# The levels of a decayed recurrence multiplied in tiles of 32 keys, in four column groups of the array

## The diff under test

Steps 0 to 4 take 32 keys with the 16 wanted of 32 queries (step 1: 32 columns), four times for each piece, with the keys' rows in four column groups of the array; their products fill half a bank (step 1: one bank instead of two). Step 5 takes 32 keys by 32 queries, twice for each piece. Step 6 stays. The collecting tile for the masked levels has 32 columns for each piece instead of 64, and so have the mask and the masked copies. ScalarE's copies of levels 5 and 6 follow the new places, and VectorE clears two more small rectangles of the score matrix in each layer.

```diff
+OWN = 32
-        am_own = buf_a[:, :]
+        am_own = buf_a[:, 0:NCH * OWN]
 # TensorE, level
-                    for h in range(2):
-                        c, half = n * P + h * HD, slice(h * HD, (h + 1) * HD)
+                    if step == STEPS - 2:
+                        for h in range(2):
+                            c, g = n * P + h * HD, n % 2 * 2 + h
+                            m = T.matmul(ps[g * OWN:(g + 1) * OWN, b, n // 2 * OWN:(n // 2 + 1) * OWN], K[:, c:c + OWN],
+                                         Q[:, c + OWN:c + HD], start=True, stop=True)
+                        continue
+                    for g in range(P // OWN):
+                        c, own = n * P + g * OWN, slice(g * OWN, (g + 1) * OWN)
                         if step == 1:
-                            m = T.matmul(ps[half, 2 + n // 8, n % 8 * HD:(n % 8 + 1) * HD], K[:, c:c + HD],
-                                         q_two[:, :, c:c + HD].rearrange("p y (b f) -> p y b f", f=4)[:, :, :, 2:4],
+                            m = T.matmul(ps[own, b, n * 32:(n + 1) * 32], K[:, c:c + OWN],
+                                         q_two[:, :, c:c + OWN].rearrange("p y (b f) -> p y b f", f=4)[:, :, :, 2:4],
                                          start=True, stop=True)
                             continue
                         if step == 0:
-                            q = q_turned[:, c:c + HD].rearrange("p (b f) -> p b f", f=4)[:, :, 0:2]
+                            q = q_turned[:, c:c + OWN].rearrange("p (b f) -> p b f", f=4)[:, :, 0:2]
                         else:
-                            q = turns_of(Q[:, c:c + HD], step + 1)
-                        m = T.matmul(ps[half, b, n * 32:(n + 1) * 32], K[:, c:c + HD], q, start=True, stop=True)
+                            q = turns_of(Q[:, c:c + OWN], step + 1)
+                        m = T.matmul(ps[own, b, n * 16:(n + 1) * 16], K[:, c:c + OWN], q, start=True, stop=True)
 # VectorE, level: the masked copies read half a bank (step 1: one bank)
-                    take_masked(l, 0, ps[:, bank_of(0), :].rearrange("p (n x) -> p n x", n=NCH))
+                    take_masked(l, 0, ps[:, bank_of(0), 0:S].rearrange("p (n x) -> p n x", n=NCH))
...
 # VectorE, clearing the score matrix
-                        V.memset(buf_c[HD:P, :].rearrange("p (n t) -> p n t", n=NCH)[:, :, 0:HD], 0.0).then_inc(am_zero, 1)
+                        am = buf_c[:, :].rearrange("p (n t) -> p n t", n=NCH)
+                        V.memset(am[HD:P, :, 0:HD], 0.0).then_inc(am_zero, 1)
+                        for g in (1, 3):
+                            V.memset(am[g * OWN:(g + 1) * OWN, :, (g - 1) * OWN:g * OWN], 0.0).then_inc(am_zero, 1)
                         V.memset(am_own, 0.0).then_inc(am_zero, 1)
 # ScalarE, level
-                    for h in range(2):
-                        half = slice(h * HD, (h + 1) * HD)
-                        i = copy(am[half, :, half], am_own[half, :].rearrange("p (n t) -> p n t", n=NCH))
+                    for g in range(P // OWN):
+                        own = slice(g * OWN, (g + 1) * OWN)
+                        i = copy(am[own, :, own], am_own[own, :].rearrange("p (n t) -> p n t", n=NCH))
...
+                elif lv == LEVELS - 2:
+                    for e in range(2):
+                        for h in range(2):
+                            rows, got = slice(h * HD, h * HD + OWN), slice((2 * e + h) * OWN, (2 * e + h + 1) * OWN)
+                            i = copy(am[rows, e::2, h * HD + OWN:(h + 1) * HD],
+                                     ps[got, b, 0:S].rearrange("p (n t) -> p n t", t=OWN))
                 else:
-                    got = ps[:, b, :].rearrange("p (n b m) -> p n b m", n=NCH, m=m)
-                    for k in range(P >> lv):
-                        rows = slice(2 * m * k, 2 * m * k + m)
-                        i = copy(am[rows, :, 2 * m * k + m:2 * m * (k + 1)], got[rows, :, k % (HD >> lv), :])
+                    for g in range(P // OWN):
+                        rows = slice(g * OWN, g * OWN + m)
+                        i = copy(am[rows, :, g * OWN + m:(g + 1) * OWN],
+                                 ps[rows, b, 0:S].rearrange("p (n t) -> p n t", t=m))
```

More of the change, by code:

```diff
@@ L67 @@
 C1_W = 2458
-C2 = {"band": (0, 768), "cos": (768, 832), "sin": (832, 896), "level": (896, 896 + AM_DVE * HD)}
-C2_W = 896 + AM_DVE * HD
+C2 = {"band": (0, 768), "cos": (768, 832), "sin": (832, 896), "level": (896, 896 + AM_DVE * OWN)}
+C2_W = 896 + AM_DVE * OWN
 ZFQ, ZFK, ZFV, ZNQ, ZKC, ZVC, ZKS, ZVS, ZKW, ZVW, ZFF, ZNG = (
@@ L1796, in take_masked @@
                 else:
-                    dve.wait_ge(am_zero, 2 * (l + 1))
+                    dve.wait_ge(am_zero, 4 * (l + 1))
                 V.copy_predicated(own[:, :, :, 1 if lv else 0, :],
@@ L1832, in level @@
                 if step == 1:
-                    both = ps[:, 2:4, :].rearrange("p a (n y x) -> p (a n) y x", y=2, x=32)
+                    both = ps[:, bank_of(1), :].rearrange("p (n y x) -> p n y x", y=2, x=16)
                     take_masked(l, 1, both[:, :, 0, :])
@@ L1836, in level @@
                 elif step < 4:
-                    take_masked(l, lv, ps[:, bank_of(step), :].rearrange("p (n x) -> p n x", n=NCH))
+                    take_masked(l, lv, ps[:, bank_of(step), 0:S].rearrange("p (n x) -> p n x", n=NCH))
             def half_heads(c, j):
@@ L2628, in shape_constants @@
     ang = [((s + a * P).astype(f) * freq[None, :]).astype(f) for a in range(TT)]
-    t, own = np.arange(HD)[None, :], s % HD
+    t, own = np.arange(OWN)[None, :], s % OWN
     levels = [(own == t)]
```

## The program it belongs to

```python
def hgrn2(q, f_logit, i, lb):
    # S_t = diag(f_t) S_{t-1} + (1 - f_t) i_t^T,  o_t = S_t^T q_t, in chunks of tokens
    qf = silu(q)
    logf = logaddexp(log(max(lb, 1e-20)), log1p(-lb) + log_sigmoid(f_logit))
    k = -expm1(logf)
    ...
        diff = b[:, :, :, None, :] - b[:, :, None, :, :]           # b = cumsum of logf
        decay = where(causal, exp(where(causal, diff, 0.0)), 0.0)
        scores = einsum('bhtd,bhsd,bhtsd->bhts', qch, kch, decay)
        o = einsum('bhts,bhsv->bhtv', scores, vch) + ...           # and the state of earlier chunks
```

## Where the time went without the edit

| | |
|---|---|
| median of 3 runs | 994.51 us (994.33 to 994.84) |
| the profiled execution | 994.41 us, span 992.6 us |
| granted TensorE clock, mean | 0.998 |
| TensorE matmul busy | 975.2 us, 98%, 6425 matmul records |
| TensorE weight load busy | 833.9 us, 84% |
| VectorE busy | 819.4 us, 83% |
| ScalarE busy | 671.8 us, 68% |
| GpSimd busy | 51.4 us, 5% |

### One profiled run, no edit

One profiled execution on the slowest core, in us unless ns is written; L12 is line 12 of the kernel. 1 busy time (PEld: TensorE's weight loads), 2 busy tenths in 40 slices (PEclk: granted clock), 3 DMA queues, 4 the chain that ended last, 5 costly groups with the idle time before them and its releaser, 6 DMA issues.

```text
span 992.6 us, 17068 instructions
## 1 busy us (share of the span) xinstructions
PE 975.2 (98%) x6425; PEld 833.9 (84%) x6425; DVE 819.4 (83%) x1596; ACT 671.8 (68%) x1350; POOL 51.4 (5%) x48
## 2 busy tenths in 40 slices
PE   8999999999999999999999999999999999999997
PEld 6878979977888888888878999988887999988885
DVE  5889768868999999999988878798578977697684
ACT  6475667557889889898874677846446477764652
POOL 1202000002002020020000000000001000000010
PEclk9999999999999999999999999999999999999999
DMA  8643263444999999999955433343453543333421
GB/s 349 224 171 111 103 249 133 169 172 167 376 379 351 403 364 365 386 357 377 405 186 180 182 128 128 128 155 144 150 212 143 180 152 143 129 128 128 171 86 42
DMA packets 32083, 210.98 MB, mean 213 GB/s; under 512 B 3584, under 2 KB 3584, under 8 KB 9216
## 3 DMA queue, kind: packets, MB, share of 16 engines
q1 hardware_dynamic: 30416, 204.22, 54.8%
q10 hardware_dynamic: 1584, 5.64, 1.6%
HBM read 208.80 MB, written 1.05 MB: 211 GB/s over the span
## 4 chain that ended last, share of the span: by engine, by line
PE 87%; DVE 6%; ACT 4%; issue 2%; DMA 1%; POOL 1%; DVEq 0%; POOLq 0%; ACTq 0%
PE ps L606 25%; PE ps L608 24%; PE ps L607 24%; PE ps L611 4%; PE ps L773 2%; PE ps L1105 2%; PE ps L803 2%; DVE w_lo L458 2%; DMA ring<-in_panels 1%; ACT s_buf L2098 1%; POOL stat L470 1%; ACT w_hi L2054 1%; PE ps L1097 0%; ACT gates L2128 0%; PE ps L826 0%
## 5 line engine op out<-in xcount | busy, mean ns | idle before, releaser
L458 DVE TENSOR_TENSOR w_lo<-ring,w_hi 128x512 fp32r<-128x512 f32 (+1 forms) x624 | 393.8, 685 | 65.9 <-ACT w_hi L2054 64.5
L2054 ACT ACTIVATE w_hi<-ring 128x512 fp32r<-128x512 f32 (+1 forms) x624 | 355.3, 623 | 102.8 <-PE ps L608 95.1
L606 PE MATMUL ps<-w_hi,op_rows 128*128 128x512 f32 (+2 forms) x784 | 306.5, 391 | 6.3 <-DVE op_rows L1253 2.0
L608 PE MATMUL ps<-w_hi,op_rows 128*128 128x512 f32 (+2 forms) x784 | 300.9, 384 | 0.0
L607 PE MATMUL ps<-w_lo,op_rows 128*128 128x512 f32 (+2 forms) x784 | 300.5, 383 | 0.0
L606 PEld LDWEIGHTS ps<-w_hi,op_rows 128*128 128x128 f32 x784 | 147.3, 188 | 39.1 <-DVE w_lo L458 5.5
L608 PEld LDWEIGHTS ps<-w_hi,op_rows 128*128 128x128 f32 x784 | 147.3, 188 | 29.5
L607 PEld LDWEIGHTS ps<-w_lo,op_rows 128*128 128x128 f32 x784 | 147.5, 188 | 27.1
L606 PE MATMUL ps<-op_rows,w_hi 128*128 128x256 f32 x544 | 158.6, 292 | 0.0
L607 PE MATMUL ps<-op_rows,w_hi 128*128 128x256 f32 x544 | 153.8, 283 | 0.0
L608 PE MATMUL ps<-op_rows,w_lo 128*128 128x256 f32 x544 | 153.7, 283 | 0.0
(11 more groups left out here) (269 smaller groups left out, 1166.1 us busy)
## 6 DMA issues: line engine op xcount, KB each, us to landing
ring<-in_panels SPq DMA_DIRECT2D x161, 1024.0 KB, 5.1
keys<-in_panels SPq DMA_DIRECT2D x16, 1024.0 KB, 7.1
two_ends<-in_panels SPq DMA_DIRECT2D x16, 1024.0 KB, 7.3
cst<-in_c ACTq DMA_DIRECT2D x1, 1229.0 KB, 9.1
ring<-in_panels ACTq DMA_DIRECT2D x2, 512.0 KB, 5.8
buf_a<-in_pre ACTq DMA_DIRECT2D x2, 512.0 KB, 6.0
keys<-in_post ACTq DMA_DIRECT2D x2, 512.0 KB, 3.7
out<-head SPq DMA_DIRECT2D x2, 512.0 KB, 2.6
```

Source lines behind the costliest of these rows:

```text
L458: return V.tensor_tensor(o, a, b, op)
L606: T.matmul(o, l[0], r[0], start=start, stop=False)
L608: return T.matmul(o, l[1], r[0], start=False, stop=stop)
L2054: return A.activation(o, a, ACT.Copy, scale=scale)
```

## On the chip

Run time went down by 0.66%.

The changed kernel takes 987.72 us (987.65 to 989.29) against 994.67 us for the kernel before in the same comparison: a ratio of 0.9934, with a 95% interval of 0.9917 to 0.9952. It is 6.95 us faster, where 10 us slower was forecast.

What follows compares the result with a forecast made beforehand. The prediction took TensorE to bound the second block: ten steps at 1.08 us more each add 10.8 us, step 5 gives back up to 0.5 us, making 1004.5 us, range 993 to 1015.

Steps and rivals of the forecast that it cites:

- the load of the weights, not the streaming, sets the pace: TensorE, steps 0 to 4: loading 64 weight columns in two groups gives 27 of 31 ns; 32 in four, 7 ns.
- a floor takes over at about 24 ns: TensorE, steps 0 to 4: unseen issue floor of 24 ns a record, 3.07 us a step, 10.8 us added in all.
- The strongest case to the other side: TensorE's steps: floor near 12 ns, 1.5 us a step, ten steps give back 4.5 us, time 989.5 us; faster had chance 0.12.
- step 5 gives back up to 0.5 us: TensorE, step 5: with as many records as before, it gives back up to 0.5 us.
- time on TensorE passes to the end: Second block: TensorE waits only some 2 us after 560 us, so time added to it is added to the end.
- the masked copies and clears of VectorE lie off the path: VectorE: ten masked copies fall from 1.08 to perhaps 0.6 us, off the path; four small clears are added.

Runs made afterwards that it cites:

- TensorE's part alone: The kernel before with only the new matmul loops of steps 0 to 5; VectorE's masked copies and ScalarE's copies as before: 986.81 us, ratio 0.9917.

## Afterwards

### Why the prediction was wrong

The main cause of the measured outcome is that a matmul of the changed steps follows the last one after 9.4 ns, where 31 ns stood before: doubling the records (64 to 128 a step) at less than a third of the distance makes a step of 1.20 us out of one of 1.99. With this part of the change alone the kernel took 986.81 us against 994.74 us before in the same comparison. It needs both halves of the change: with the narrower matmuls in two column groups a step took 2.16 us.

**That the load of the weights, not the streaming, sets the pace: borne out for two groups of 64 columns, open below.** It was read from two groups of other matmuls, one with 128 weight columns and 16 streamed (107 ns a record) and one in four groups (256 columns, 32 records in 1.93 us), and it gave 27 of the 31 ns to the load of 64 columns in two groups. When the changed steps wrote to two column groups only, a record took 16.9 ns, close to the half of 31 that half the weight columns ask for; with four groups it took 9.4 ns, where the load alone says 7, and there half the weight columns changed little, so the load no longer binds, as the prediction said. But 16.9 ns in two groups and 9.4 in four are 34 and 38 ns inside one group, so a distance inside the group can explain both without the load; no run separates the two.

**That a floor takes over at about 24 ns: this is the step that failed.** The prediction took a value from the middle between 15.6 ns, where the change would cost nothing, and 31 ns, and named it unseen. No row bounded it from below; the rows bounded it only from above. With the measured 9.4 ns its own formula gives 128 x 9.4 = 1.20 us a step, not 3.07, and eight steps give 6.3 us back where each of ten was to cost 1.08 us. There is a floor, but near 9 ns: with 16 weight columns in place of 32 the step took 1.16 us, hardly less. What sets it stays open. The strongest case to the other side, a floor of 12 ns, still had the steps too slow, and its 989.5 us leaves out its own microsecond of waits: 4.5 us from the steps and 0.5 us from step 5, less 1 us, give 990.5 us.

The Trainium skill, TensorE: Matmul & The Clock Gate, section "Wait — 56ns, not 53.3ns?", says that start-to-start does not drop below about 25 ns however few columns are streamed. The rows here differ: 9.4 ns between records, each a matmul with a weight load of its own, in four column groups, and 16.9 ns in two. The measurement decides: for tiles in separate column groups that figure is no bound.

**That step 5 gives back up to 0.5 us: too little on TensorE, too much in the end.** Step 5, which takes half as many keys with as many records as before, fell from 2.06 to 0.76 us a layer, and all of it went into a wait. With step 5 alone put back to 64 keys the kernel took 987.67 us, the same as the 987.72 us of the changed one.

**That time on TensorE passes to the end, because it waited for others only 2 us: right for time added, wrong for time taken away.** The prediction said it of added time, and its faster case allowed 1 us of waits. With two column groups in place of four, eight steps were 7.7 us longer together, and the one execution took 7.5 us more than the changed kernel. But small waits say that the others were in time, not by how much. ScalarE's chain of copies from the end of step 4 to the copy of the next bank ended at 685.58 us in the kernel before, and step 5 at 685.60: no slack at all. With step 5 shorter by 1.3 us and the four copies of 32 rows (2.55 us) in place of two of 64 rows (2.1 us), TensorE waits 1.83 us a layer. The prediction's sum has no term for ScalarE, though the change gives it these four copies for two. Leaving two of the four copies out cut the wait to 0.5 us and the time to 985.01 us. Some 3.7 of the 10.5 us that the steps gave went here.

**That the masked copies and clears of VectorE lie off the path: right.** The ten masked copies fell from 1.08 to 0.62 us each, 4.6 us in all, yet the kernel with TensorE's part alone, and the long masked copies, was no slower (986.81 us against 987.72).

### What to carry to other kernels

A floor that no row shows may lie anywhere below the shortest distance seen, so the forecast has to price the low end as seriously as the high one; here narrower matmuls (31 to 16.9 ns) and more column groups (16.9 to 9.4 ns) each paid with nearly a factor of two, until about 9 ns a record. Before time is taken from the busiest engine, follow the other engines' unbroken chains beside it to the point where it next needs them: a wait of zero can be a tie, and then what is gained behind the start of that chain is lost. Count the copies, too, when a tile is cut into more groups of rows: four of ScalarE's copies of 32 rows by 512 took 2.55 us where two of 64 by 1024, with twice the elements, took 2.13, and in the kernel before two copies of 32x512 and two of 64x512 out of PSUM took nearly the same (1.18 and 1.20 us).

### What the runs showed of the hardware

TensorE's clock can fall behind a wait of 1.83 us, and need not. In the profiled execution of the changed kernel both layers have the same wait; in the first the granted clock stayed at full speed, in the second it fell to half, 1.2 GHz, within 1 us of its end. Both stretches of after (us, then busy time of TensorE's matmuls and loads, VectorE, ScalarE and GpSimd, granted clock, DMA share, GB/s):

```profile
681.00:683.00 2.00, 0.62 (x3) 0.57 (x4) 2.00 (x4) 1.96 (x6) 0.00 (x0) 1.00 0.79 303
683.00:686.00 3.00, 3.00 (x15) 2.47 (x14) 3.00 (x5) 2.95 (x7) 0.00 (x0) 1.00 0.32 131
```

```profile
913.00:914.00 1.00, 0.07 (x1) 0.11 (x1) 1.00 (x3) 0.98 (x3) 0.00 (x0) 1.00 0.82 311
914.00:915.00 1.00, 1.00 (x4) 0.81 (x5) 1.00 (x2) 0.98 (x4) 0.00 (x0) 0.72 1.02 434
915.00:917.00 2.00, 2.00 (x6) 1.56 (x5) 2.00 (x4) 1.97 (x5) 0.00 (x0) 0.50 0.21 86
917.00:918.00 1.00, 1.00 (x4) 0.79 (x3) 1.00 (x3) 0.89 (x2) 0.00 (x0) 0.58 0.08 16
918.00:920.00 2.00, 2.00 (x11) 1.65 (x10) 1.88 (x4) 1.16 (x2) 0.00 (x0) 1.00 0.73 217
```

Before the fall TensorE had step 5's 64 short matmuls and then nothing to multiply until 913.92 us. At half the clock the matmuls of 512 columns stand 0.43 us apart in place of 0.23, eight of them. That gives 1.6 us, and this execution, at 989.29 us, is 1.5 to 1.6 us longer than the three others, at 987.65 to 987.79.

That the wait brought the fall about is not shown. In the execution with 16 keys the clock fell behind the same wait (1.86 us) in the first layer and not in the second, and it fell once more in the first block, where the rows just before have no wait on TensorE above 0.50 us; with two column groups it held behind 1.84 us in both layers. The two falls with 16 keys:

```profile
227.00:228.00 1.00, 1.00 (x4) 0.80 (x3) 0.62 (x6) 0.88 (x2) 0.00 (x0) 0.50 0.00 0
...
684.00:685.00 1.00, 1.00 (x3) 0.81 (x4) 1.00 (x2) 0.98 (x4) 0.00 (x0) 0.50 0.93 385
```
